# Moving conditioning blocks and software-queue loads in a two-layer decoder trunk on eight cores

**Profile.** How to read it: one execution, slowest core, us unless ns; L and a number is a source line. 1 busy time by engine, 2 the same in 40 slices (tenths; PEclk the granted TensorE clock), 3 DMA queues, 4 the chain that set the end, 5 groups by cost and what they waited for, 6 DMA issues and landing times.

```text
span 1437.8 us, 23864 instructions; the slowest of 8 cores (1418.8 to 1437.8 us)
## 1 busy us (share of the span) xinstructions
PE 1298.7 (90%) x8312; PEld 728.4 (51%) x8312; DVE 767.4 (53%) x1231; ACT 538.3 (37%) x985; POOL 68.4 (5%) x101
## 2 busy tenths in 40 slices
PE   2789797668999999999999979789999999999996
PEld 1435465334555555455555546455555555555552
DVE  2356452565675644344444575777544444445767
ACT  2362286576554311111111666787211111113343
POOL 1000000011220001000000000000000000000000
PEclk9889899678999999999999999899999999999998
DMA  9935775871000405937340012043040401200222
GB/s 193 237 67 82 134 124 97 144 130 31 1 1 1 89 0 81 162 59 126 59 87 1 1 32 57 1 89 69 21 89 1 67 1 24 44 1 1 44 96 96
DMA packets 51025, 94.86 MB, mean 66 GB/s; under 512 B 20448, under 2 KB 42080, under 8 KB 42976
## 3 DMA queue, kind: packets, MB, share of 16 engines
q0 software_dynamic: 17680, 74.51, 28.6%
q1 hardware_dynamic: 33232, 18.83, 5.6%
HBM read 144.11 MB, written 8.39 MB: 106 GB/s over the span
## 4 chain that ended last, share of the span: by engine, by line
PE 74%; DMA 9%; ACT 5%; DVE 4%; issue 4%; SPq 3%; POOL 1%; DVEq 0%; ACTq 0%; POOLq 0%
PE ps L813 20%; PE ps L802 20%; PE ps L828 19%; DMA sb<-adaw 5%; PE ps L788 4%; DMA sb<-sb 3%; PE ps L757 2%; PE ps L760 2%; PE ps L741 2%; SPq L535 2%; DMA sb<-w 1%; PE ps L774 1%; SPq L544 1%; ACT sb L971 1%; DVE sb L1197 1%
## 5 line engine op out<-in xcount | busy, mean ns | idle before, releaser
L1197 DVE SCALAR_TENSOR_TENSOR sb<-ps,sb 128x416 f32<-128x416 f32 (+2 forms) x560 | 347.6, 638 | 40.8 <-PE ps L788 16.9
L802 PE MATMUL ps<-sb 128*128 128x416 bf16 (+2 forms) x1760 | 354.2, 342 | 0.4 <-DVE sb L1191 0.4
L813 PE MATMUL ps<-sb 128*128 128x416 bf16 (+2 forms) x1760 | 353.5, 342 | 0.0
L828 PE MATMUL ps<-sb 128*128 128x416 bf16 (+2 forms) x1760 | 346.3, 337 | 5.2 <-DVE sb L1197 3.3
L1191 DVE TENSOR_TENSOR sb<-ps,sb 128x416 bf16<-128x416 f32 (+2 forms) x220 | 128.3, 583 | 412.0 <-PE ps L813 377.5
L1003 ACT ACTIVATE sb<-ps 128x416 f32<-128x416 f32 (+2 forms) x220 | 112.0, 510 | 569.1 <-PE ps L802 565.3
L813 PEld LDWEIGHTS ps<-sb 128*128 128x128 bf16 x1760 | 169.2, 97 | 145.1 <-issue 4.0
L802 PEld LDWEIGHTS ps<-sb 128*128 128x128 bf16 x1760 | 169.1, 97 | 142.4 <-issue 5.6
L828 PEld LDWEIGHTS ps<-sb 128*128 128x128 bf16 x1760 | 168.9, 97 | 140.1 <-issue 10.3
L921 ACT ACTIVATE sb<-sb 128x416 bf16<-128x416 f32 (+5 forms) x240 | 120.8, 537 | 102.3 <-DVE sb L1197 47.0
L971 ACT ACTIVATE sb<-sb 128x416 bf16<-128x416 f32 (+2 forms) x120 | 85.8, 729 | 49.7 <-DVE sb L1121 49.5
(11 more groups left out here) (69 smaller groups left out, 778.8 us busy)
## 6 DMA issues: line engine op xcount, KB each, us to landing
sb<-adaw POOLq DMA_DIRECT2D x24, 1024.0 KB, 10.7
sb<-wg POOLq DMA_DIRECT2D x8, 1024.0 KB, 8.2
sb<-wu POOLq DMA_DIRECT2D x8, 1024.0 KB, 13.7
sb<-wd POOLq DMA_DIRECT2D x8, 1024.0 KB, 17.6
sb<-x POOLq DMA_DIRECT2D x4, 1664.0 KB, 57.8
sb<-w POOLq DMA_DIRECT2D x6, 1024.0 KB, 23.6
y<-sb SPq DMA_DIRECT2D x3, 1664.0 KB, 5.4
sb<-sb SPq DMA_DIRECT2D x48, 65.5 KB, 3.2
```

Of the source, the lines that this page charges most:

```text
L802: m = e.matmul(cols(pair_banks(s)[0], n), ring[slot_of(L, p)][0][:, kc, fi * 128:(fi + 1) * 128], uv(k, j, kc), start=kc == 0, stop=kc == ...
L813: m = e.matmul(cols(pair_banks(s)[1], n), ring[slot_of(L, p)][1][:, kc, fi * 128:(fi + 1) * 128], uv(k, j, kc), start=kc == 0, stop=kc == ...
L828: m = e.matmul(bank_of(s)[:, :n], ring[slot_of(L, p)][2][:, fi, do * 128:(do + 1) * 128], z[:, fi, :n], start=fi == 0, stop=fi == nf - 1)
L1197: e.scalar_tensor_tensor(xv(k, j, c), cols(bank_of(s), n), gate, xv(k, j, c), ALU.mult, ALU.add).then_inc(dve_x.sem, 1)
```

**Starting point.**

| what | value |
|---|---|
| median of 3 runs | 1435.82 us |
| profiled execution, own time | 1439.73 us |
| its span on the slowest core (3) | 1437.8 us |
| spans of the other cores | 1418.8 to 1432.8 us |
| TensorE busy | 1298.7 us, 90% |
| VectorE / ScalarE busy | 53% / 37% |

**Reference program.**

```
for i in range(2):
    mod = silu(c) @ ada_w[i] + ada_b[i]          # 1024 -> 6144, per sequence
    sh_m, sc_m, g_m, sh_f, sc_f, g_f = split(mod, 6)
    h = rms_norm(x, norm_mix_g[i]) * (1 + sc_m) + sh_m
    y = conformer_conv(h) if i == 0 else multiscale_pool(h)
    x = x + (1 + g_m) * y
    h = rms_norm(x, norm_ffn_g[i]) * (1 + sc_f) + sh_f
    x = x + (1 + g_f) * ((silu(h @ w_gate) * (h @ w_up)) @ w_down)
return rms_norm(x, final_g)
# conformer_conv: h @ w1 -> a * sigmoid(g) -> causal depthwise conv, 31 wide
#                 -> layer_norm -> silu -> @ w2
```

**Change tried.**

1. `w1(3)` and `w2(0)` are no longer issued ahead of `ALL`. They and the loads of blocks 9 and 10 are `HELD`: each is placed behind one step of the second sweep, and POOL waits there until the last pw1 step ahead of it is done.
2. Blocks 4 to 8 move from the second sweep into the first (`BLOCKS`). The loads of blocks 5 and 7 use the first block's buffer, which is free from then on, so two loads can be under way. Block 5 is loaded right behind block 4, ahead of the sweep.
3. Block 9 moves from behind the sweeps to step 8 of the second sweep, block 10 to step 15. Blocks 11 and up keep their turn.
4. `w2(1)` waits for the landing of the second part of up load 7 and no longer for the landing of the first part of store 7, and stands ahead of the next block's load.
5. In the first sweep the squares of tile 2 come ahead of `("pw1", 3, 0)`, and the two tile-1 steps of chunks 2 and 3 move one place back.
6. Layer 1's blocks take other places within their units (`late`), and two of the weight loads come 2 and 1 units later.

```diff
+HELD = {1: ("w1", 3), 5: ("ada", 9), 9: ("w2", 0), 11: ("ada", 10)}
+BLOCKS = {(1, 2): [("mods", 4), ("ada", 6)], (3, 2): [("mods", 5), ("der", 0, "gm"), ("ada", 7)], (1, 3): [("mods", 6), ("ada", 8)],
+          (3, 3): [("mods", 7)], (2, 4): [("mods", 8)]}
...
-    out += [("pw1", 0, 1), ("pw1", 1, 1), ("bw", 1), ("pw1", 2, 0), ("mask", 2), ("pw1", 3, 0), ("mask", 3)]
+    out += [("pw1", 0, 1), ("pw1", 1, 1), ("bw", 1), ("pw1", 2, 0), ("mask", 2)]
...
-    out += sq("a1", 2) + [("pw1", 2, 1)] + nxt[:2] + [("pw1", 3, 1)] + nxt[2:]
+    out += sq("a1", 2) + [("pw1", 3, 0), ("mask", 3)] + nxt[:2] + [("pw1", 2, 1)] + nxt[2:] + [("pw1", 3, 1)]
...
-        steps = [("pw1", oc, j) for oc in range(4)]
+        steps = [[("pw1", oc, j)] + BLOCKS.get((oc, j), []) for oc in range(4)]
...
-    for i in range(4, 9):
-        after[1 + 4 * (i - 4)] += [("mods", i), ("ada", i + 1)]
-    after[5].append(("der", 0, "gm"))
+    for at, t in HELD.items():
+        after[at].append(t)
+    after[8] += [("mods", 9), ("der", 0, "ffn")]
+    after[15].append(("mods", 10))
...
-    out += [("rc", "a3", 0), ("mods", 9), ("der", 0, "ffn"), ("ada", 10), ("w2", 1), ("wt", 0, 0), ("wt", 0, 1)]
+    out += [("rc", "a3", 0), ("w2", 1), ("ada", 11), ("wt", 0, 0), ("wt", 0, 1)]
...
-        if k in (1, 2):
-            n = 9 + k
-            tracks.append(([("mods", n), ("ada", n + 1)] + ([("der", 0, "gf")] if k == 2 else []), 0.7, 0.7))
+        if k == 2:
+            tracks.append(([("mods", 11), ("ada", 12), ("der", 0, "gf")], 0.7, 0.7))
...
+    late = {(2, 1): 0.3, (2, 2): 0.95, (2, 4): 0.3, (3, 0): 0.95, (3, 2): 0.3, (3, 3): 0.95}
...
-        out += weave(ffn_unit(unit, before), (m, 0.5, 0.5))
-        if p == 2 and j in (0, 1):
-            out.append(("wt", 0, 3 + j))
-        elif p == 3 and j == 0:
+        at = late.get((p, j), 0.5)
+        out += weave(ffn_unit(unit, before), (m, at, at))
+        if p == 2 and j in (0, 3):
+            out.append(("wt", 0, 3 + j // 3))
+        elif p == 3 and j == 1:
...
+        def ada_at(i):
+            if i < 4:
+                return ADA4[i], d_ada4[i], 16
+            if i in (5, 7):
+                return ADA4[0], d_ada4[0], 16 * (2 if i == 5 else 3)
+            return ADA, d_ada, 16 * (i - 3 - (i > 5) - (i > 7))
...
-                        e.wait_ge(d_v[(NCH - 1) % 3], up_need(NCH - 1, 0))
+                        e.wait_ge(d_up[(NCH - 1) % 3], up_need(NCH - 1, 1))
...
                 ada(4)
-                w1(3)
-                w2(0)
+                ada(5)
                 for s in ALL:
+                    if s in HELD.values():
+                        t = [t for t in ALL[:ALL.index(s)] if t[0] == "pw1"][-1]
+                        e.wait_ge(pe_pw1.sem, pe_pw1.at[t])
                     if s[0] == "ada":
                         ada(s[1])
+                    elif s[0] == "w1":
+                        w1(s[1])
```

More of the change, by code:

```diff
@@ L147, in first_order @@
         out += [("glu",) + t[1:], ("mask", t[1])]
-    out += [("pw1", 0, 1), ("pw1", 1, 1), ("bw", 1), ("pw1", 2, 0), ("mask", 2), ("pw1", 3, 0), ("mask", 3)]
+    out += [("pw1", 0, 1), ("pw1", 1, 1), ("bw", 1), ("pw1", 2, 0), ("mask", 2)]
     nxt = norm("a1", 2)
-    out += sq("a1", 2) + [("pw1", 2, 1)] + nxt[:2] + [("pw1", 3, 1)] + nxt[2:]
+    out += sq("a1", 2) + [("pw1", 3, 0), ("mask", 3)] + nxt[:2] + [("pw1", 2, 1)] + nxt[2:] + [("pw1", 3, 1)]
     for j in TILES[2:]:
-        steps = [("pw1", oc, j) for oc in range(4)]
+        steps = [[("pw1", oc, j)] + BLOCKS.get((oc, j), []) for oc in range(4)]
         if j + 1 < NTL:
             nxt = sq("a1", j + 1) + norm("a1", j + 1)
-            out += nxt[:8] + steps[:1] + nxt[8:11] + steps[1:2] + nxt[11:14] + steps[2:3] + nxt[14:17] + steps[3:] + nxt[17:]
+            out += nxt[:8] + steps[0] + nxt[8:11] + steps[1] + nxt[11:14] + steps[2] + nxt[14:17] + steps[3] + nxt[17:]
         else:
             for oc in range(4):
-                out += steps[oc:oc + 1] + [("cm", oc // 2, 2 * (oc % 2) + q) for q in range(2)]
+                out += steps[oc] + [("cm", oc // 2, 2 * (oc % 2) + q) for q in range(2)]
     base = [(oc, j) for oc in (4, 5) for j in TILES]
@@ L575, in ada @@
                     src = adaw_d[L, b].rearrange("p (k c) -> p k c", k=NCH)
[L576 to L579, removed]
+                    if i > 4:
+                        e.wait_ge(pe_mod.sem, pe_mod.at["mods", {5: 0, 6: 4, 7: 5, 8: 6}.get(i, i - 1)])
+                    elif i == 4:
                         e.wait_ge(pe_mod.sem, pe_mod.at["mods", 1])
-                    else:
-                        e.wait_ge(pe_mod.sem, pe_mod.at["mods", i - 1])
-                    e.dma_start(out=ADA, in_=src).then_inc(d_ada, 16)
+                    buf, landed, _ = ada_at(i)
+                    e.dma_start(out=buf, in_=src).then_inc(landed, 16)
                 def w1(b):
@@ L702, in mods @@
                     i = s[1]
[L703 to L708, removed]
+                    w, landed, count = ada_at(i)
+                    e.wait_ge(landed, count)
                     if s == of("mods")[0]:
```

**After the run.** New time over old: 0.9857, so faster.

The changed kernel takes 1420.12 us (median of 4 runs) against 1437.09 before; the ratio is 0.9857, with a 95% interval of 0.9813 to 0.9900. Faster, and by 1.4 to 1.6%, where 2.1% had been forecast. Runs in which the cores of a die ran disturbed, up to 1605 us, are left out of the ratios; without them the medians are 1418.01 us against 1435.82 and 1415.72 against 1437.85, so 18 to 22 us were gained, not 30. Both results lie near the upper end of the forecast's range of 1396 to 1420 us.

A forecast was written before the change was run, and what follows sets the result against it. TensorE was taken as the limit from 345 us, earlier stalls carried through, chiefly copies held by 3 MB of loads; terms -4.8 + 2.0 - 17.9 - 5.5 - 0.9 - 4.8 = -31.9 us, 2 given back: 1406 us, range 1396 to 1420.

The forecast's parts named there:

- Tile 2's norm, -4.8: First sweep: tile 2's squares ahead of one pw1 step give 2.7 us, keeping the full clock 2.1.
- Five blocks in the first sweep, +2.0: First sweep: five blocks cost TensorE 4.7 us, waits for VectorE's scaling hide 2.7, leaving +2.0.
- The held loads, -17.9: Second sweep: stalls and three blocks fewer give 16.2 us together, SyncE's tail 1.7 more.
- rival 1: Second sweep: four held loads each still stall copies, SyncE's tail stays; price 11 us, so 1417; chance 0.17.
- w2(1) and block 9, -5.5: Ahead of pw2: w2(1) landing before its use gives 4.0 us, block 9 leaving tile 0's layer norm 1.5.
- Blocks 10 and 11, -0.9: Block 10 leaves tile 0's pw2, -0.9 us; block 11's wait of 7.6 us goes, priced at 0.
- Layer 1's blocks, -4.8: Layer 1: block 14's wait of 3.23 us and the lower clock behind it go, 4.8 us together.
- Rival 2: First sweep: blocks 6 to 8 each wait 5 us for their loads, 15 us, so 1421; chance 0.06.
- Rival 3: pw2 stage bound by ScalarE and VectorE: the 5.5 us at w2(1) fall into another wait; 1411; chance 0.09.
- Rival 4: Second sweep: each held load costs the first clash's 9.45 + 2.1 us, 46 us in all, so 1448; chance 0.03.
- (a): First sweep: pw1 of chunk 0, tile 2, starts near 78 us and its second half runs at full clock.
- (c): Second sweep: SyncE's eight chunk 0 stores take 6 to 8 us; no convolution step of chunks 1, 2 waits over 2.

The follow-up runs named there:

- the repeated profile: The kernel before, without edit, profiled once more: mean of the eight spans 1426.5 us, slowest core 1436.0 us.
- the repeat: The changed kernel, without edit, measured and profiled once more: 1417.24 us, ratio 0.9840 to the kernel before.

**Why the prediction was right or wrong.**

The direction, the place of the gain and its largest part were right; the size was 30 us and came out as 18 to 22. By its steps:

*What bounds the kernel.* Right that all that is gained before 345 us is carried to the end, and that the clash at 126 to 150 us is the largest single stall. Choosing core 3 was wrong for the metric: the repeated profile has another slowest core, and the mean of the cores moved by 17.7 us where core 3 moved by 29.5. That core 3's own 29.5 comes near the sum of 31.9 is luck. Up to the second convolution of chunk 7 it had gained 11.9 us, where 20.7 were forecast; the rest came in stretches where the sum had less or nothing (4.0 and not 0.9 from pw2 to the full-clock gate step, 2.9 and not 0 behind the load of block 23).

*Tile 2's norm, -4.8.* The step is worth 2.8 (squares undone). The other 2.1 stood on the full clock being kept over a wait of 1.44 us; it was not kept. On core 3 eight matmuls of 0.34 us followed the wait, one every 0.56 us, and the clock had fallen by their end.

*Five blocks in the first sweep, +2.0.* Measured +3.5. Two sizes were off and one cost was missing. The 0.94 us of a block overlap what follows: with the next step 0.80 us behind its start, five cost 4.0 us and not 4.7. The cover of 2.7 us was wrong: only a block behind the last pw1 step of a tile lies in the wait, and on core 3 that hid 0.16 us at tile 3 and 0.73 at tile 4. That leaves 3.1. From tile 2 to the second sweep the cores that kept the full clock took 48.3 us, and 45.3 with all blocks back, 3.0 more. The missing cost is the clock: 1.9 us more on the four cores where it fell, so 0.9 in the mean of the eight.

*The held loads, -17.9.* This is the term that failed most: -10.3 in the mean, and -9.7 on core 3 itself. Of its parts, the 9.45 us and the low clock behind it did go, and SyncE's last stretch took 29.5 us, near the 30.4 worked out. What came in their place is rival 1 in part. Loads of 1 MB still hold the copies: 1.64 us at chunk 3 behind block 9's load, and 5.03 plus 2.1 at chunk 5, where I had let two loads 11 us apart pass as separate. With either of that pair alone in the sweep, or the two 20 us apart, none of the eight cores waited at chunk 5. So it was not each load that cost its 2.4 us, as rival 1 had it, but one of them a little and one pair 7 us. On seven of the eight cores of the repeat chunk 5 waits 3.8 to 4.8 us; core 6, which waits at neither chunk, has a span of 1398.4 us. Rival 1 had been given 0.17. Its 1417 us agrees with the measured time by luck: this term missed by 7.6 us in the mean, not 11, and the rest of the miss came from the other terms. With the two loads apart and w2(0) out of the sweep the term reaches -15.5. The reading that eights after store 0 take 5 to 6.4 us was wrong too; store 1 took longer before:

```profile
155.00 8.88 SPq L544 DMA_DIRECT2D sb<-sb  x8
```

*The rule on turns.* I read the Trainium skill's page DMA: Bandwidth & Descriptors ("Queues, rings and completion order") as speaking against rival 1: turns protect a small copy. By that page the turns go by packet, and I took all packets as if they were of one size. The trace shows the turns. DMA queues of core 3 in the kernel before, from 131 to 148 us with the 3 MB in flight (packets, MB, share of the 16 engines), and then from 150 to 155 with no load left:

```profile
q0 software_dynamic: 359, 2.68, 96.8%
q1 hardware_dynamic: 357, 0.17, 4.9%
...
q1 hardware_dynamic: 2272, 1.05, 116.8%
```

One packet of the copies to one of the loads, as the page has it. But a load's packet carries 8192 bytes and a copy's 516 or 524, so the copies get a sixteenth of the bytes, 21 packets a microsecond, against 454 once they are alone. A copy of 65.5 KB and a load of 1 MB have 128 packets each: a copy lasts as long as a load beside it. Eight copies would let 8 MB of loads pass, so a batch is held for as long as the software queue has work. The 14.65 us of up load 2 with 3 MB in flight agree with it, and so do the 10.5 us of the last copy of up load 5, issued behind a batch that w2(0) had held and with block 10's load in flight. So that rule, read with the sizes of the packets, was for the rival, and the sentence of the prediction that sets it against the rival is wrong.

*w2(1) and block 9, -5.5.* Measured -4.1 for the stretch. Nothing of it comes from w2(1)'s new wait (undone, pw2 starts at the same time); 3.1 come from block 10's load no longer standing ahead of it and block 9 no longer ahead of the layer norm. Those two were not taken apart. The prediction had block 10's load right and gave part of the gain to the earlier leaving, which was not needed.

*Blocks 10 and 11, -0.9.* Measured -1.2 from pw2 to the gate step. The wait of 7.6 us at block 11 went and gave nearly nothing back, as priced: the layer norm of tile 2 sets that stretch.

*Layer 1's blocks, -4.8.* Measured -4.1 to -5.1 with the part undone, -3.1 against the kernel before. The mechanism was right: no wait at blocks 13 to 16 on core 3. It is not quite free of waits: in the repeat core 7 waits twice for a block of layer 1, 1.75 and 1.69 us.

Rival 2 did not occur: no block of the first layer waits for its load in the changed kernel. Rival 3 did not show as a wait of its own. Rival 4 is refuted: even 3 MB together cost 4.3 us against the spread loads. Rival 5: the loads do leave apart. Of the bounds, the lower one is a slip: 1406 less 1.9 and 3.8 is 1400, not 1399.

Of the signs that were named, (b), (e) and (f) came true on core 3. (a) held for the start and failed for the clock, and (d) failed: 238.2 us, not 230. (c), named above all, was nearly met: store 0 took 8.34 us on core 3, a little over the 6 to 8 forecast, and chunks 1 and 2 do not wait. It watched the place of the old clash, and the new one came at chunks 3 and 5.

What stays open: why the clock falls at tile 3 on some cores and not on others, in the same program; why SyncE's waits differ so much between cores of one execution; and 0.8 us that the mean loses again behind the load of block 23.

**What to carry to other kernels.**

When small strided copies share the DMA engines with large loads, count packets, not bytes: spread each large load so that its whole length passes between two batches that someone waits for, and if no such gap exists, put it behind the last batch, even at the price of a short wait there. Where the metric is the slowest of several equal cores, make the sum on the mean core and repeat the profile; the slowest core of one execution had the stalls that vary at their longest here (29.5 us gained, 17.7 in the mean). A step is hidden in a wait only if it stands behind what starts the wait (0.73 of 1.11 us hidden at tile 4, nothing with the block a step earlier).

**What the hardware showed that was not expected.**

- While large loads are in flight, packets of small copies pass about one for one with theirs, 516 or 524 bytes against 8192: 357 to 359 in 17 us on core 3 of the kernel before; with the 3 MB put back, 252 to 478 against 313 to 332 from 137 to 152 us, by core.
- SyncE's own issues slow down beside the loads: eight issues that take 5.1 to 5.8 us later in the same sweep took 14.65 us beside 3 MB of loads, and 16.20 in the earlier trace rows. With the 3 MB put back, the issuing slowed not with the first batch after the loads but with the next (store 0 took 7.49 us, up load 2 14.65).
- The granted clock fell to 0.50, the 1.2 GHz level, after 1.44 us of idle time followed by eight matmuls that left 0.23 us idle after each 0.34; with 1.11 us of idle time and only two such matmuls it stayed at 1.00 on all eight cores. With a block of 32 one-column matmuls (0.94 us) just ahead of that wait, then 0.94 us long, it fell on four of the eight cores, and in the second execution on three.
